# Pairwise sums of squares on GpSimd ahead of eleven of the column sums on TensorE

### What does this kernel compute?

```python
def rmsnorm(x, g):
    xf = x.astype(jnp.float32)
    y = xf * lax.rsqrt(jnp.mean(xf * xf, axis=-1, keepdims=True) + EPS)
    return (y * g.astype(jnp.float32)).astype(x.dtype)

for l in range(DEPTH):
    ...
    h = rmsnorm(x, g_pre_mix[l]) * (1.0 + sc1) + sh1
    proj = h @ w_in[l]
    ...
    y_b = (u_b * causal_dwconv(u_c * u_x, conv_w[l], conv_b[l])) @ w_bout[l]
    merged = jax.nn.sigmoid(z_a) * y_a + jax.nn.sigmoid(z_b) * y_b
    x = x + gt1 * rmsnorm(merged @ w_o[l], g_post_mix[l])
    h = rmsnorm(x, g_pre_ffn[l]) * (1.0 + sc2) + sh2
    up = causal_dwconv(h @ w_up[l], ffn_conv_w[l], ffn_conv_b[l])
    gate, val = jnp.split(up, 2, axis=-1)
    ff = (jax.nn.gelu(gate, approximate=True) * val) @ w_down[l]
    x = x + gt2 * rmsnorm(ff, g_post_ffn[l])
```

### What was edited?

For eleven sums (`PAIRED`: norm 2 in all three tiles of both token groups, norm 3 in tile 1 of both, norm 4 in tiles 0 and 1 of the first group and tile 0 of the second) GpSimd adds the squares of chunks 4 to 7 to those of chunks 0 to 3, in place, as one addition over 4 x 342 columns per partition, once both ScalarE's and VectorE's squares are there. TensorE then sums four chunks in place of eight and waits for GpSimd. The additions stand in GpSimd's stream between its weight loads. Eight of the paired sums are also moved to later in TensorE's stream (norm 2 of tile 0 by two groups, norm 3 of tile 1 by three, norm 2 of tile 2 by two, norm 4 in the first token group, both tiles, by one); norm 2 of tile 1 and norm 4 of the second token group keep their places. ScalarE's `rs` and evacuations and VectorE's `postnorm` parts are moved accordingly.

```diff
--- before.py
+++ after.py
@@ -35,6 +35,7 @@
 CORE_TOK = 2048
 FS = 17
 TAILC = 4
+PAIRED = {(2, g, n) for g in range(NG) for n in range(3)} | {(3, 0, 1), (3, 1, 1), (4, 0, 0), (4, 0, 1), (4, 1, 0)}
 TOKENS_AT = {(0, 3): (0,), (0, 5): (1,), (0, 7): (2, 3, 4), (1, 5): (6,), (1, 6): (7,), (1, 7): (8,)}
 FP = 6
 
@@ -323,6 +324,7 @@
         RE, A0, A1, GE, GB = sem("r"), sem("tap2"), sem("taps"), sem("gelu"), sem("gbuf")
         FEA, FED = sem("ff_act"), sem("ff_dve")
         BM = sem("tmpb")
+        SQP = sem("sq_pairs")
         XTL = [sem(f"xtok{s}") for s in range(3)]
         XTA = sem("xtok_mean")
         XTS, RSL, RSQ, RSW, RBL = sem("xtok_sum"), sem("rst_ln"), sem("rst"), sem("rst_st"), [sem(f"rst_ld{n}") for n in range(NTILE)]
@@ -395,12 +397,16 @@
                     m.then_inc(*FULL.on("ada", j))
 
             def ones(which, g, n):
-                e.wait_ge(*SQA.at(which, g, n))
-                if which != 1 or g == 0:
-                    e.wait_ge(*SQD.at(which, g, n))
+                paired = (which, g, n) in PAIRED
+                if paired:
+                    e.wait_ge(*SQP.at(which, g, n))
+                else:
+                    e.wait_ge(*SQA.at(which, g, n))
+                    if which != 1 or g == 0:
+                        e.wait_ge(*SQD.at(which, g, n))
                 first = {1: 0, 2: XM, 3: XM, 4: XO}[which]
                 run(("ss", which, g, n), wide(n, first),
-                    [(ONES[:, :], sq4(c, n) if which == 4 else hv(c, n, first)) for c in range(NCH)])
+                    [(ONES[:, :], sq4(c, n) if which == 4 else hv(c, n, first)) for c in range(4 if paired else NCH)])
 
             def fold_ready(p):
                 e.wait_ge(*WFA.at("fold", p, 2 if p < 3 else 3))
@@ -602,7 +608,7 @@
                             proj("ZB", g, c + 2, n, XM)
                         if n == 2 and c == 0:
                             ones(3, g, 0)
-                        if n >= 1 and c == 1:
+                        if (n, c) in ((1, 2), (2, 1)):
                             ones(2, g, n - 1)
                     if n < NTILE - 1:
                         proj("ZB", g, 0, n + 1, XM)
@@ -613,13 +619,14 @@
                     e.wait_ge(*MG.at("b", g, n, NCH - 1))
                     for c in range(NCH):
                         wo(g, n, c)
-                        if n == 2 and c == 4:
+                        if n == 2 and c == 7:
                             ones(3, g, 1)
 
                 up(g, 1, 0)
                 up(g, 2, 0)
+                up(g, 3, 0)
                 ones(2, g, 2)
-                for f in range(3, FP):
+                for f in range(4, FP):
                     up(g, f, 0)
                 h2_ready(g, 1)
                 up(g, 0, 1)
@@ -658,7 +665,7 @@
                 for n in range(NTILE):
                     for c in range(NCH - TAILC, NCH):
                         down(g, c, n)
-                        if n >= 1 and c == 5:
+                        if n >= 1 and c == 6:
                             ones(4, g, n - 1)
 
         @block.scalar
@@ -911,14 +918,14 @@
                 for n in range(NTILE):
                     if n >= 1:
                         sig_b(g, n, 2)
-                    if n == 1:
-                        rs(2, g, 0, RSB[0])
                     if n == 2:
                         rs(3, g, 0, RSA[0])
                         prenorm_h(2, g, 0, 16, 24)
                         rs(2, g, 1, RSB[1])
                     for c in range(3 if n >= 1 else 2, NCH):
                         sig_b(g, n, c)
+                        if (n, c) == (1, 4):
+                            rs(2, g, 0, RSB[0])
                     if n < NTILE - 1:
                         sig_b(g, n + 1, 0)
                         sig_b(g, n + 1, 1)
@@ -937,16 +944,18 @@
                         if n == 2 and c >= 4:
                             squares2(g, n, 2 * c - 8)
                             squares2(g, n, 2 * c - 7)
-                        if n == 2 and c == 5:
+                        if n == 2 and c == 7:
                             rs(3, g, 1, RSA[1])
 
                 prenorm_h(2, g, 1, 16, 24)
                 r_evac(g, 1, 0)
                 r_evac(g, 2, 0)
+                r_evac(g, 3, 0)
                 rs(2, g, 2, RSB[0])
                 e.wait_ge(*XR.at(2, g, 1, NCH - 1))
                 for f, k in ((3, 0), (4, 1), (5, 3)):
-                    r_evac(g, f, 0)
+                    if f >= 4:
+                        r_evac(g, f, 0)
                     square3(g, 2, k)
                     if f >= 4:
                         square3(g, 2, k + 1)
@@ -1397,8 +1406,9 @@
                                 prenorm_x(2, g, 0, k, RSA[0], 16, 24)
                             if g == 0 and c == 1:
                                 mask(2)
-                        if n >= 1 and 2 <= c < 5:
-                            postnorm2(g, n - 1, c - 2)
+                        first = 4 - n
+                        if n >= 1 and first <= c < first + 3:
+                            postnorm2(g, n - 1, c - first)
                         if g == 0 and (n, c) in TOKENS_AT:
                             for t in TOKENS_AT[n, c]:
                                 token_sums(t)
@@ -1457,7 +1467,7 @@
                         if n < 2 and c == 6:
                             for k in range(NCH):
                                 prenorm_x(1, g + 1, n + 1, k, RSA[(n + 1) % 2], 0, 0)
-                        if n == 2 and c == 5:
+                        if n == 2 and c == 6:
                             postnorm4(g, 1, 0, 4)
                     square4(g, n, n - 1)
                     if n == 1:
@@ -1498,8 +1508,31 @@
                 if plan[i][0] == ("T", 3):
                     load(2)
                 ring(i)
+            def pair_sums(which, g, n):
+
+                e.wait_ge(*SQA.at(which, g, n))
+                e.wait_ge(*SQD.at(which, g, n))
+                if which == 4:
+                    sq = SQ[:, 0:NCH * wide(n, XO)].rearrange("p (c t) -> p c t", c=NCH)
+                else:
+                    lo, hi = span(n, XM)
+                    sq = H[:, :].rearrange("p (c t) -> p c t", c=NCH)[:, :, lo:hi]
+                e.tensor_tensor(sq[:, 0:4, :], sq[:, 0:4, :], sq[:, 4:8, :], ALU.add).then_inc(*SQP.on(which, g, n))
+
             for i in range(NSLOT, len(plan)):
+                last = plan[i - NSLOT][0]
+                if last[0] == "ZB" and last[2] == 0:
+                    pair_sums(2, last[1], 0)
+                if last[0] == "BO" and last[2] == 0:
+                    pair_sums(2, last[1], 1)
+                if last[0] == "WO" and last[2] == 2:
+                    pair_sums(3, last[1], 1)
+                if last[0] == "FG" and last[2] == 0:
+                    pair_sums(2, last[1], 2)
+                if last in (("DN", 0, 4, 0), ("DN", 0, 5, 0)):
+                    pair_sums(4, 0, last[2] - 4)
                 ring(i)
+            pair_sums(4, 1, 0)
 
         @block.sync
         def _(e):
```

### What did one profiled run look like?

One profiled execution on the slowest core, in us unless ns is written; L12 is line 12 of the kernel. 1 busy time (PEld: TensorE's weight loads), 2 busy tenths in 40 slices (PEclk: granted clock), 3 DMA queues, 4 the chain that ended last, 5 costly groups with the idle time before them and its releaser, 6 DMA issues.

```text
span 997.1 us, 19764 instructions; the slowest of 8 cores (994.9 to 997.1 us)
## 1 busy us (share of the span) xinstructions
PE 961.5 (96%) x7028; PEld 649.1 (65%) x7028; DVE 675.5 (68%) x987; ACT 522.2 (52%) x962; POOL 90.0 (9%) x176
## 2 busy tenths in 40 slices
PE   2999999999999999999999999999999999999996
PEld 1666666666666666666666666666666666666675
DVE  2579744567655998995489754542675599899247
ACT  2375322234577888881454332223567788886132
POOL 2102111100100010001010000000010100000000
PEclk9899999999999999999999999999999999999999
DMA  8999989951682854334959993350185463331205
GB/s 193 198 184 188 172 137 170 172 165 44 92 142 30 141 97 81 61 59 98 224 112 164 216 250 67 64 86 1 22 134 100 63 108 66 60 57 32 45 21 150
DMA packets 30753, 111.29 MB, mean 112 GB/s; under 512 B 3344, under 2 KB 5776, under 8 KB 29120
## 3 DMA queue, kind: packets, MB, share of 16 engines
q0 software_dynamic: 24256, 85.74, 51.9%
q1 hardware_dynamic: 6400, 24.27, 7.8%
HBM read 178.68 MB, written 10.49 MB: 190 GB/s over the span
## 4 chain that ended last, share of the span: by engine, by line
PE 91%; DVE 3%; issue 2%; ACT 2%; DMA 1%; DVEq 0%; ACTq 0%; POOLq 0%
PE ps L382 75%; PE ps L489 14%; DMA aX<-xT 1%; PE ps L439 1%; PE ps L392 1%; DVE aS L1050 1%; DVE aS L1162 0%; DVE aS L1151 0%; DVE aT L1037 0%; ACT aH L690 0%; PE ps L455 0%; DVE bns L1132 0%; ACT aT L670 0%; ACT L726 0%; ACT aT L673 0%
## 5 line engine op out<-in xcount | busy, mean ns | idle before, releaser
L382 PE MATMUL ps<-aH,ring 128*128 128x342 bf16 (+2 forms) x4360 | 646.0, 308 | 1.1 <-ACT aG L702 1.1
L382 PEld LDWEIGHTS ps<-aH,ring 128*128 128x128 bf16 x4360 | 421.6, 97 | 213.3 <-issue 1.7
L489 PE MATMUL ps<-aG,ring 128*128 128x342 bf16 (+2 forms) x1166 | 154.6, 294 | 0.0
L489 PEld LDWEIGHTS ps<-aG,ring 128*128 128x128 bf16 x1166 | 108.4, 97 | 45.4 <-issue 0.4
L382 PE MATMUL ps<-aG,ring 128*128 128x342 bf16 x768 | 119.0, 307 | 3.4 <-ACT aS L726 1.8
L382 PEld LDWEIGHTS ps<-aG,ring 128*128 128x128 bf16 x768 | 73.9, 97 | 41.9 <-issue 5.0
L738 ACT ACTIVATE aS<-ps 128x342 f32<-128x342 f32 x156 | 62.3, 453 | 29.7 <-PE ps L382 28.5
L1364 DVE TENSOR_TENSOR aS<-ps,aS 128x342 f32<-128x342 f32 (+1 forms) x48 | 24.7, 515 | 60.3 <-PE ps L382 60.3
L726 ACT ACTIVATE aS<-ps 128x342 f32<-128x342 f32 x48 | 21.0, 457 | 68.2 <-PE ps L382 64.0
L738 ACT ACTIVATE aG<-ps 128x342 f32<-128x342 f32 x108 | 44.1, 454 | 22.3 <-PE ps L382 21.7
L901 ACT ACTIVATE aS<-ps 128x342 f32<-128x342 f32 (+1 forms) x48 | 21.9, 456 | 60.7 <-PE ps L382 60.5
(11 more groups left out here) (107 smaller groups left out, 938.0 us busy)
## 6 DMA issues: line engine op xcount, KB each, us to landing
ring<-w_up POOLq DMA_DIRECT2D x44, 512.0 KB, 9.3
ring<-w_in POOLq DMA_DIRECT2D x40, 512.0 KB, 13.4
ring<-w_ada POOLq DMA_DIRECT2D x24, 512.0 KB, 14.2
ring<-w_down POOLq DMA_DIRECT2D x32, 352.0 KB, 4.9
aS<-xrow SPq DMA_DIRECT2D x9, 512.0 KB, 5.7
yT<-aX SPq DMA_DIRECT2D x3, 1368.0 KB, 14.6
ring<-w_bout POOLq DMA_DIRECT2D x8, 512.0 KB, 9.6
ring<-w_o POOLq DMA_DIRECT2D x8, 512.0 KB, 9.5
```

The source lines that it names most:

```text
L382: m = e.matmul(ps[:, 0:cols], l, r, start=i == 0, stop=i == len(pairs) - 1)
L489: m = e.matmul(ps[:, 0:wide(n, XO)], wd(g, c, f), gb(f, n), start=f == 0, stop=f == NFF - 1)
```

### How long did it take before?

| | |
|---|---|
| median of 3 runs | 999.05 us |
| the profiled execution's own time | 998.77 us |
| its span on the slowest core | 997.1 us |
| spans of the 8 cores | 994.9 to 997.1 us |
| granted TensorE clock, mean | 0.992 to 0.993 |
| TensorE busy (matmul) | 961.5 us, 96% of the span |
| VectorE / ScalarE / GpSimd busy | 68% / 52% / 9% |
| chain that ended last: TensorE / VectorE / ScalarE / issue | 91% / 3% / 2% / 2% |

### What was expected?

TensorE was taken to bound the kernel, with 91% of the chain its own. The terms 6.4 - 1.2 - 0.6 - 0.4 = 4.2 us, nearly 4 us with GpSimd's possible waits, gave 995.1 us, range 992.4 to 998.6.

### What happened to the run time?

The edit hardly moved the run time (+0.18%).

The changed kernel takes 1000.84 us (median), the kernel before 999.05 us: a ratio of 1.0018, 95% interval 1.0011 to 1.0025. It is 1 to 2.5 us slower, where a gain of 4 us was forecast.

What follows compares the result with a forecast made beforehand.

Steps and rivals of the forecast that it cites:

- eleven half sums of 0.58: Eleven sums on TensorE: four chunks take 0.58 us where eight take 1.16, giving back 6.4 us at most.
- norm 2 tile 1: lost in the wait for ScalarE: TensorE's 0.96 us wait for ScalarE after this sum swallows the 0.58 us saved, in both token groups: 1.2 us lost.
- first group, wait for the last merge of tile 1: Norm 2 tile 0's saving goes into a 0.98 us wait for VectorE: 0.6 us lost; none in the second group.
- last sum of norm 3: TensorE arrives 1.2 us sooner, VectorE's last square perhaps 0.3 us later: about 0.2 us lost for each token group.
- TensorE waits for GpSimd itself: GpSimd's additions at norms 2 and 3 of tile 1 just fit, the latter perhaps with 0.2 us of waiting each.
- norm 4 loses nothing: The paired sums of norm 4 lose none of their saving in waits: 0 us lost.
- The duration of the addition: GpSimd's addition over 1368 columns takes some 3 us, estimated from VectorE's 1.8 to 2.1 us.
- strongest case for a loss: Addition takes 6 us or more; TensorE waits 10 us at norms 2 and 3 tile 1; time about 1005 us.

### Why was the prediction wrong?

The prediction said 995.1 us: 6.4 us given back by eleven half sums, less 2.2 us lost in waits, and nothing lost at norm 4. The measured time is 1000.84 us. The main cause is one of GpSimd's additions, that for norm 4 of tile 1 in the first token group. While it read its operands (2.83 us), a VectorE `scalar_tensor_tensor` with two inputs in SBUF took 3.08 us in place of 0.57. VectorE was busy without a gap from there to the squares of tile 2, so TensorE waited 3.86 us for them. Around that wait its granted clock fell to 0.50 on seven of the eight cores, which cost another 2.4 us on the slowest core and 1.6 to 1.7 us on the other six. With this one sum left on TensorE the kernel took 996.25 us (0.9969 of the time before); with two memsets in the addition's place, which keep GpSimd busy but read nothing, 997.16 us; with all the moves and no addition 1000.32 us, with a wait of 0.65 us there and the clock at full.

Step by step, all in us, for the slowest core:

| step of the prediction | forecast | measured |
|---|---|---|
| eleven half sums of 0.58 | -6.4 | -6.4 (a half sum is 0.58 on the chain) |
| norm 2 tile 1: lost in the wait for ScalarE, both groups | +1.2 | +1.2 (0.89 to 1.48, 0.96 to 1.55) |
| first group, wait for the last merge of tile 1 | +0.6 | +0.8 (0.98 to 1.79) |
| last sum of norm 3, both groups | +0.4 | +0.2 (0.15 in the first group, none in the second) |
| TensorE waits for GpSimd itself | 0 to +0.4 | +0.3, once, at norm 4 |
| norm 4 "loses nothing": wait for VectorE | 0 | +3.9 |
| clock around that wait | 0 | +2.4 (1.6 to 1.7 on six cores, none on core 2) |
| sum | -4.2 to -3.8 | +2.4, against +1.1 to +2.5 by the interval of the ratio |

With the 1.6 to 1.7 us of the six cores in place of 2.4 the sum is +1.6 to +1.7.

- **The step that failed is "norm 4 loses nothing".** The prediction gave no reason for this term. Elsewhere, at norms 2 and 3, it priced GpSimd's addition only as a delay of the sum that waits for it; what the addition does to VectorE was not asked, nor how much slack VectorE had at norm 4. In the kernel before no wait showed there, but VectorE ended the last squares at 520.62 and TensorE came to them at 521.34: 0.7 us of slack, against 2.5 us of holding. Both numbers stood in the trace of before (its timeline, the last squares and the sum):

```profile
519.69 0.93 DVE L1197 TENSOR_TENSOR aQ<-aS 128x342 bf16<-128x342 f32 x2
...
521.34 1.34 PE L382 MATMUL ps<-aQ,ones 128*128 128x342 bf16 x8
```

- **The moves took part of the slack as well.** The root of norm 4 tile 0 now stands behind ScalarE's prenorm of tile 2; ScalarE's table load, Ln and Exp then delay the evacuation that VectorE's next squares wait for (2.40 us idle before the square of chunk 7 in the changed kernel, none before). With the moves alone the wait there is 0.65 us; with ten pairs and without this addition, where TensorE comes sooner, 1.25 us. In both kernels the clock stayed at 1.00; with the hold of 2.5 us on top the wait became 3.86 us, and the clock fell on seven of eight cores.
- **The place decides, not the count.** Four of the other ten additions stretched a VectorE instruction: by 2.3 us one of nine columns, at 253.63 in the changed kernel, and by 0.4 to 1.8 us one merge each at 225.09, 697.66 and 726.15. None of them made a new wait of TensorE; behind the first, VectorE still sat idle for 1.23 us ahead of its next chain. The kernel with ten pairs, which gives only the sum of norm 4 tile 1 of the first group back to TensorE, keeps all of these additions and gains 3 us over the kernel before.
- **The duration of the addition was estimated well enough** (3 us, measured 2.47 for the squares of norms 2 and 3, 2.75 to 2.83 for norm 4), and so was the saving of norm 2 tile 1 that is lost in the wait for ScalarE (1.2 us in both token groups together). The prediction's strongest case for a loss, an addition so slow that TensorE waits for GpSimd itself, named the right engine, but the wrong mechanism: TensorE waited 0.3 us for GpSimd, and 3.9 us for the VectorE that GpSimd had held.
- **That in the first token group the saving of norm 2 tile 0 is lost, in the wait for VectorE's last merge of tile 1, was wrong too.** The forecast 0.6 us is near the 0.8 us by which this wait grew, but that is luck: with the moves alone, and no pair, the wait is 1.79 us as well. So the moves lengthened it, and the 0.58 us of the pair was kept. Three moves act there (the sum, ScalarE's root behind two more gates, VectorE's postnorm parts one step nearer to the token statistics); which of them weighs most was not tried apart.

Beside the addition 0.57 us became 3.08 us; beside the memsets it stayed 0.57; and an instruction with one input in SBUF and the other in PSUM kept its 0.52 us inside another addition (at 224.47, with the addition from 223.15 to 225.63). The Trainium skill, page "SBUF — State Buffer", section "Who interferes with whom", has a rule for this: a VectorE instruction with two SBUF inputs contends with a GpSimd instruction that reads SBUF, not with one that only writes it, and the pair of ports that they share is an exclusive lock. All three measurements agree with it. The memsets also leave out the computing, and what GpSimd computes was not varied by itself.

### What carries over to other kernels?

An elementwise operation that is moved to an idle GpSimd is not free for VectorE: if it reads SBUF, add up to its full length to every VectorE chain with two SBUF inputs that it can overlap (2.5 us for the 2.83 us here), and compare that with the slack of this chain at the next point where the bounding engine waits for it. Slack is read from the trace as the distance between the producer's end and the consumer's start, even where no wait is shown; a stretch without waits can have 0.7 us of it. A stall of TensorE is to be priced with the clock that it may cost: here waits of 3.83 to 4.00 us took nothing more on one core, 1.6 to 1.7 us on six and 2.4 us on one, and waits of up to 1.95 us, in the experiments, none. One core that kept its clock is no relief for a time that the slowest of eight sets.

### What did the runs show of the hardware?

A VectorE instruction over nine columns, which takes 0.17 us alone, took as long as the GpSimd addition beside it. The timeline of the changed kernel:

```profile
253.60 2.47 POOL L1520 TENSOR_TENSOR aH<-aH 128x1368 bf16<-128x1368 bf16 x1 [11.46 <-ACT aH L783]
253.63 2.47 DVE L1153 TENSOR_TENSOR rst<-rst,bna 128x9 f32<-128x9 f32 x1
```

It is the clearest sign of a hold in this case: its length has nothing to do with its work. Such a row counts as busy, not as idle, so no list of waits names it; it shows in the total busy time of VectorE (9.5 us more for the same 987 instructions) and in the maximum of a line's durations, here for L1175:

```profile
L1175 DVE SCALAR_TENSOR_TENSOR aX<-aS,der,aX x88: 561/568/3083, 234.5 to 984.7; 128x342 f32<-128x342 f32 x72, 128x340 f32<-128x340 f32 x16
```
